# Six gate halves of the own rows: heads 0 and 2 to 6 instead of heads 1 to 6

**Profiler page.** One profiled execution on the slowest core, in us unless ns is written; L12 is line 12 of the kernel. 1 busy time (PEld: TensorE's weight loads), 2 busy tenths in 40 slices (PEclk: granted clock), 3 DMA queues, 4 the chain that ended last, 5 costly groups with the idle time before them and its releaser, 6 DMA issues.

```text
span 1232.8 us, 14345 instructions; the slowest of 8 cores (1216.7 to 1232.8 us)
## 1 busy us (share of the span) xinstructions
PE 1195.3 (97%) x5597; PEld 989.6 (80%) x5597; DVE 780.1 (63%) x856; ACT 501.6 (41%) x631; POOL 388.1 (31%) x238
## 2 busy tenths in 40 slices
PE   6989999999999999999999999999999999999986
PEld 5868888888888878878888888988878878878874
DVE  4765655565555659596576388941344565799878
ACT  4523334333243345253433326311143443657654
POOL 4536445454454445255302700102413233000000
PEclk9999999999999999999999999999999999999999
DMA  9655335453444498695532012105324454699993
GB/s 271 205 165 191 134 129 170 162 196 134 148 146 162 172 256 256 203 281 190 179 119 71 20 56 81 35 1 171 125 102 171 172 204 137 236 305 346 336 308 141
DMA packets 61011, 212.26 MB, mean 172 GB/s; under 512 B 7300, under 2 KB 7684, under 8 KB 50960
## 3 DMA queue, kind: packets, MB, share of 16 engines
q1 hardware_dynamic: 59632, 206.53, 50.4%
q10 hardware_dynamic: 1312, 4.81, 1.3%
HBM read 179.02 MB, written 32.24 MB: 171 GB/s over the span
## 4 chain that ended last, share of the span: by engine, by line
PE 79%; DMA 8%; DVE 8%; ACT 2%; POOL 2%; issue 1%; SPq 0%; DVEq 0%
PE banks L1076 9%; PE banks L1075 9%; PE banks L1077 9%; PE banks L408 8%; PE banks L409 7%; PE banks L410 7%; DMA mixer<-in_w_own 5%; PE banks L743 5%; PE banks L745 5%; PE banks L746 5%; PE banks L1661 2%; DVE x_transposed L376 2%; DMA own_weights<-d_sums 2%; PE banks L402 2%; POOL segments L229 1%
## 5 line engine op out<-in xcount | busy, mean ns | idle before, releaser
L229 POOL TENSOR_TENSOR segments<-raw,segments 128x1024 fp32r<-128x1024 f32 x25 | 70.3, 2823 | 219.5 <-ACT segments L224 191.2
L789 POOL TENSOR_TENSOR segments<-sums,segments 128x512 fp32r<-128x512 f32 x60 | 82.9, 1394 | 150.6 <-ACT segments L782 150.6
L1077 PE MATMUL banks<-x_transposed,segments 128*128 128x512 f32 x320 | 124.5, 389 | 0.0
L1076 PE MATMUL banks<-x_transposed,segments 128*128 128x512 f32 x320 | 124.5, 389 | 0.0
L1075 PE MATMUL banks<-x_transposed,segments 128*128 128x512 f32 x320 | 124.5, 389 | 0.0
L224 ACT CAST segments<-raw 128x1024 fp32r<-128x1024 f32 x56 | 58.3, 1048 | 138.1 <-DMA raw<-in_w_split 88.0
L408 PE MATMUL banks<-x_transposed,segments 128*128 128x512 f32 (+1 forms) x256 | 98.9, 387 | 11.0 <-DVE x_transposed L848 10.0
L936 ACT COPY mixer<-banks 128x512 f32<-128x512 f32 x60 | 35.3, 589 | 165.8 <-PE banks L1077 163.3
L1075 PE MATMUL banks<-mixer_parts,segments 128*128 128x512 f32 x240 | 94.5, 394 | 6.0 <-issue 4.2
L409 PE MATMUL banks<-x_transposed,segments 128*128 128x512 f32 (+1 forms) x256 | 97.5, 381 | 0.0
L410 PE MATMUL banks<-x_transposed,segments 128*128 128x512 f32 (+1 forms) x256 | 97.1, 379 | 0.0
(11 more groups left out here) (274 smaller groups left out, 2850.7 us busy)
## 6 DMA issues: line engine op xcount, KB each, us to landing
mixer<-in_w_own SPq DMA_DIRECT2D x36, 1024.0 KB, 16.2
raw<-in_w_split SPq DMA_DIRECT2D x57, 512.0 KB, 3.9
mixer<-in_w_ffn SPq DMA_DIRECT2D x42, 512.0 KB, 6.4
own_weights<-in_w_own SPq DMA_DIRECT2D x12, 1024.0 KB, 17.7
h_sums<-mixer SPq DMA_DIRECT2D x11, 1024.0 KB, 4.0
d_sums<-mixer SPq DMA_DIRECT2D x11, 1024.0 KB, 4.3
raw<-in_w_ffn SPq DMA_DIRECT2D x20, 512.0 KB, 4.2
own_weights<-h_sums SPq DMA_DIRECT2D x39, 256.0 KB, 4.6
```

Of the source, the lines that this page charges most:

```text
L229: nc.gpsimd.tensor_tensor(lo, raw[n % 2], hi, ALU.subtract).then_inc(w_split, 1)
L789: nc.gpsimd.tensor_tensor(lo, src, hi, ALU.subtract).then_inc(sem("f_split"), 1)
L1076: nc.tensor.matmul(bank, wh[:, c], BL[j][:, k, :], start=False, stop=False, skip_group_check=True)
L1077: last = nc.tensor.matmul(bank, wl[:, c], BH[j][:, k, :], start=False, stop=k == 3, skip_group_check=True)
```

**Timings so far.**

- time, median of 3 runs: 1235.34 us (1234.87 to 1235.73)
- time of the profiled execution: 1234.56 us
- its span on the slowest core (core 3): 1232.8 us; all cores 1216.7 to 1232.8 us
- TensorE (PE) busy: 1195.3 us, 97% of the span
- VectorE (DVE), ScalarE (ACT), GpSimd (POOL) busy: 63%, 41%, 31%
- granted TensorE clock: 0.992 to 0.998 on all cores
- the eight heads on core 3: from about 886 us to about 1070 us

**Task.**

```python
proj = x @ w_in + b_in
qk_a, v_a, o_a, i_a, f_a, qkv_b, gates = jnp.split(proj, SPLIT_IDX, axis=-1)
...
# stick-breaking attention, 8 heads: z = q.k, over all s < t
z = jnp.einsum("bhtd,bhsd->bhts", qb, kt) * scale
...
y_a = head_norm(h_a, mh_norm_g) * jax.nn.sigmoid(o_a)
g_a, g_b = jnp.split(gates, 2, axis=-1)
merged = sigmoid(g_a) * (y_a @ w_branch_a) + sigmoid(g_b) * (y_b @ w_branch_b)
return merged @ w_mix_out
```

**Patch.** The first gate half moves from behind head 1's scores to a place between head 0's query and head 0's scores; the other five stay behind the scores of heads 2 to 6. The pieces now run K0, Q0, four of the first half, K1, Q1, K2, Q2, four of the second half, and so on. With this the low parts of K1 and Q1 are made by GpSimd behind its start of the attention constants, those of the first half's first two pieces by VectorE ahead of the head norm (head_vector), and the gate biases are loaded behind Q1's piece. ScalarE copies K1 and Q1 in head 0, ahead of the sigmoid of head 0's scores. No computation is added or left out.

```diff
--- before.py
+++ after.py
@@ -51,14 +51,14 @@
 
 
 OWN_HALVES = 6
-HALF_HEAD = 1
+HALF_HEADS = [0, 2, 3, 4, 5, 6]
 B_K, B_Q, B_OWN = [], [], []
 N_SPLIT = B_KQ
 for _h in range(H_B):
     B_K.append(N_SPLIT)
     B_Q.append(N_SPLIT + 1)
     N_SPLIT += 2
-    if HALF_HEAD <= _h < HALF_HEAD + OWN_HALVES:
+    if _h in HALF_HEADS:
         B_OWN += range(N_SPLIT, N_SPLIT + 4)
         N_SPLIT += 4
 B_DVE = list(range(B_KA[1], B_V[1])) + B_OWN
@@ -1901,7 +1901,7 @@
 
 
         def half_of(h):
-            return h - HALF_HEAD if HALF_HEAD <= h < HALF_HEAD + OWN_HALVES else None
+            return HALF_HEADS.index(h) if h in HALF_HEADS else None
 
         def gate_half_tensor(pe, i):
 
@@ -2362,7 +2362,7 @@
 
             for n in range(B_KQ + 4, N_SPLIT):
                 load(sp, n)
-                if n == B_KQ + 5:
+                if n == B_Q[1]:
                     gate_biases(sp)
                     sp.dma_start(PT.rearrange("p (k n) -> p k n", k=2), p_t.rearrange("k p n -> p k n"))\
                         .then_inc(sem("x_or_p_in"), 16)
@@ -2405,10 +2405,10 @@
             pool.wait_ge(sem("p_lo"), H_A)
             lo_mix(pool, B_V[1])
             lo_mix(pool, B_V[1] + 1)
-            for n in range(B_V[1] + 2, B_KQ + 4):
+            for n in range(B_V[1] + 2, B_KQ + 2):
                 lo_mix(pool, n)
             at_start_pool(pool)
-            for h in range(2, H_B):
+            for h in range(1, H_B):
                 lo_mix(pool, B_K[h])
                 lo_mix(pool, B_Q[h])
 
@@ -2447,8 +2447,12 @@
                 qb_tensor(pe, h)
                 if h >= 1:
                     av_tensor(pe, h - 1)
+                if h == 0:
+
+                    pe.wait_ge(sem("num_evac"), 1)
+                    gate_half_tensor(pe, 0)
                 z_tensor(pe, h)
-                if half_of(h) is not None:
+                if h and half_of(h) is not None:
                     gate_half_tensor(pe, half_of(h))
             branch_a_tensor(pe, 0)
             flip_tensor(pe, H_B - 1)
@@ -2515,14 +2519,12 @@
                 if h == 0:
                     head_scalar(act)
                 k_scalar(act, h)
-                if h and B_K[h] + 4 < N_SPLIT:
+                if B_K[h] + 4 < N_SPLIT:
                     hi_mix(act, B_K[h] + 4)
                 if h == H_B - 1:
                     ya_hi(act, 0)
                     ya_hi(act, 1)
                 qb_scalar(act, h)
-                if h == 0:
-                    hi_mix(act, B_K[0] + 4)
                 if B_Q[h] + 4 < N_SPLIT:
                     hi_mix(act, B_Q[h] + 4)
                 if h == H_B - 1:
@@ -2531,10 +2533,13 @@
                     y_scalar(act, h - 1)
                 if h == 5:
                     yb_hi(act, 0)
+                if h == 0:
+                    hi_mix(act, B_K[1])
+                    hi_mix(act, B_Q[1])
                 keep_scalar(act, h)
                 if half_of(h) is not None:
                     for n in B_OWN[4 * half_of(h):4 * half_of(h) + 4]:
-                        if n + 4 < N_SPLIT:
+                        if B_Q[1] < n + 4 < N_SPLIT:
                             hi_mix(act, n + 4)
                     gate_scalar(act, half_of(h))
                     if half_of(h) == OWN_HALVES - 1:
@@ -2610,10 +2615,12 @@
             for k in range(KC - 2, KC):
                 ut_vector(dve, k)
             v_vector(dve, 1, range(TT))
+            for n in B_OWN[0:2]:
+                lo_dve(dve, n)
             head_vector(dve)
             for h in range(H_B):
                 own = B_OWN[4 * half_of(h):4 * half_of(h) + 4] if half_of(h) is not None else []
-                for n in own[0:2]:
+                for n in own[0:2] if h else []:
                     lo_dve(dve, n)
                 if h >= 1:
                     flip_vector(dve, h - 1)
@@ -2718,8 +2725,8 @@
     kq = []
     for h in range(H_B):
         kq += [ck_b[h:h + 1], cq_b[h:h + 1]]
-        if HALF_HEAD <= h < HALF_HEAD + OWN_HALVES:
-            kq.append(own[h - HALF_HEAD])
+        if h in HALF_HEADS:
+            kq.append(own[HALF_HEADS.index(h)])
     w_split = np.concatenate([rows(wv[:, 0:HALF], 2), columns(wif), ck[0:2], cq[0:1], ck[2:4], cq[1:4],
                               rows(wv[:, HALF:], 2), *kq])
```

**Forecast.** The prediction took TensorE to bound the heads, so that only its gaps count: a new gap of 2.7 us less 1.0 us gained makes 1.7 us slower, 1236.9 us, between 1234.7 and 1239.0 us.

**Effect.** New time over old: 1.0027, so close to no change.

| | before | changed |
|---|---|---|
| time, median, measured together | 1235.11 us (8 runs) | 1237.43 us (8 runs) |
| ratio to the kernel before | | 1.0027, 95% interval 1.0015 to 1.0039 |
| profiled execution | 1234.56 us | 1242.38 us |
| its span on the slowest core | 1232.8 us | 1240.7 us (core 3) |

The changed kernel is slower by 0.15 to 0.39%, that is 1.9 to 4.8 us. The forecast said 1236.9 us, 1.7 us slower and within 0.2%; the time came out in its range, and the loss somewhat above the forecast one. The ratios and the medians of the second group of experiments leave out executions in which a die ran slower at a lower granted clock, and in the first group every execution, those of the kernel before too, was of that kind (granted clocks of 0.84 to 0.95, 1292 to 1364 us), so that only the gaps of its traces are read.

A forecast was written before the change was run, and what follows sets the result against it.

The forecast's parts named there:

- TensorE is bound, only gaps count: In the heads: TensorE is almost without a gap, so reordered matmuls take the same time and only gaps count.
- The gain of 1.0 us: Heads: the 0.83 us wait before head 0's scores and one of six low-part waits, 0.16 us, go.
- The new gap ahead of head 1's keys: Head 1's keys: K1 ready at 908.8 us, TensorE done with head 0's scores at 906.1 us; gap 2.7 us.
- The later heads have the old pattern: Heads after head 1's keys: order as before, so no further gap is added to the sum.
- The sum: Whole kernel: 2.7 - 1.0 = 1.7 us slower, within 0.2% (2.5 us); 1236.9 us.

The follow-up runs named there:

- second group of experiments: Another chip, with times: changed kernel again 1237.1 us, its gate biases early 1235.8 us, its K1 and Q1 in a side place 1234.4 us; kernel before 1235.3 us.
- first group: Changed kernel again, with gate biases early, with K1 and Q1 in a side place, with both; read by gaps only: 4.1, 2.6, 0.9, 0.95 us.

**Why the prediction was right in its time, and where a step of it missed.**

K0, K1 and K2 are the weight pieces of the keys of heads 0, 1 and 2, Q1 that of head 1's query; hi and lo are the high and the low part made of a piece. The mean over the eight cores is meant where nothing else is said.

The main cause: the gate half in head 0 takes four places in the order of the pieces, so that K1, which had been loaded and split ahead of the heads, could only be loaded once a raw buffer came free in head 0. TensorE stood 1.4 to 2.8 us, 1.9 us on average, ahead of head 1's keys. When K1 and Q1 alone were loaded into a buffer of their own, this gap and nearly all of a second one behind it went, and the cores' mean span fell from 1.7 us above the kernel before to 1.0 us below it.

- **TensorE is bound, only gaps count.** Right in the main. The cores' spans moved with TensorE's gaps in all three kernels timed: gaps +1.0, +0.8 and -0.8 us against the kernel before, mean spans +1.7, +0.9 and -1.0 us. But a gap cost more than its length where the granted clock fell behind it, as it did on three of eight cores in the first trace of the changed kernel and on one in another: some 1.5 us on each. The kernel before had no such fall in its heads. The forecast had no term for this.
- **The gain of 1.0 us.** Right. The 0.83 us between head 0's query and its scores stood on all eight cores before and on none after, since the gate half covers them. With K1 and Q1 in a buffer of their own, which keeps this gain and drops the new gaps, the mean span came out 1.0 us below the kernel before.
- **The new gap ahead of head 1's keys, forecast at 2.7 us.** The mechanism was right link for link: evacuation of K0, hi and lo of the half's third piece, load, hi and lo of K1. The size was off by one term. From that third piece's lo to K1's hi the forecast took 4.9 us, from another load in the steady pattern; on the slowest core it took 3.8 us (901.33 - 897.52). The other terms held: 2.35 us for the lo on GpSimd, where 2.36 us was forecast. On the slowest core the gap was 1.7 us; in another trace it reached 4.2 us on one core.
- **"The later heads have the old pattern."** This is the step that failed. The forecast followed K1 and stopped. K2's raw load waits for K1's low part, so it left late, at 904.8 us on the slowest core, and stood behind 1.6 MB of gate biases and p, which the change had moved behind Q1's load. K2's hi came 10.5 us later; the next piece through the buffer was late too, and its hi stands ahead of head 1's query in ScalarE's program. Head 1's scores waited 3.75 us on the slowest core, 0.2 to 2.5 us on three other cores, and not at all on the other four. With the biases loaded early, where they delay nothing, this second gap was on none of the eight cores in either of two traces. The mean span was then 0.9 us above the kernel before in place of 1.7 us, a difference that is not clear of noise.
- **The sum.** Forecast 2.7 - 1.0 = +1.7 us. The time was 1237.43 us against 1236.9 us, and that it came so close is in part luck. The term that was too big (1.9 us in place of 2.7 us) and the one that was left out (the second gap, 0.9 us) nearly cancelled; with 0.5 us for the lower clock and 0.1 us for longer waits in later heads, the eight heads of the first trace took 2.4 us more than before (163.4 against 161.0 us). By the ratio of the times, +0.27% (0.15 to 0.39%), the loss was some 3.3 us, about twice the forecast one.
- **The slowest core.** Its span was 7.9 us longer than that of the slowest core before. In its heads it lost 8.6 us: 7.1 us of gaps more (1.7 us ahead of head 1's keys, 3.75 us ahead of its scores, two waits of 1.45 us in place of 0.16 us in later heads, less the 1.0 us gained) and 1.5 us of lower clock. But it had come to the heads 2.9 us sooner, and what follows them took 2.0 us longer. Such differences lie between any two cores: the eight cores of that execution came to the heads at 888 to 899 us. That a delay on some cores only weighs more in the slowest core's time than in the mean is likely, and was not shown apart from this.
- **What stays open.** How the loss is shared between the two gaps: K1 in a buffer of its own removes both, and the worth of early biases in time was not clear of noise. Why the queue took 7.5 us on one core and 13.4 us on another for the same loads. Why the clock fell behind some gaps and not behind others as long. And on single cores of several traces, the kernel before among them, one or two of the later heads' waits for a low part were 1.45 us in place of 0.16 us; this was not followed up.

**What to carry to other kernels.**

Filling a hole in the busiest engine moves the hole along the stream that feeds it: work taken to the front takes places in the order of loads, and what stood there loses its lead. Follow the displaced piece, and then the next piece through the same buffer, until one has slack again; each link hands its delay on, and a bulky load that was moved out of the first one's way can stand in the second one's. Where the time is that of the slowest of several cores, look at the gap on every core, not at one. And look at the granted clock right behind a new gap: here a fall of a few us at four places added some 1.5 us each.

**What the runs showed that was not expected.**

The same four loads took quite different times on the cores of one execution: p landed 7.5 us after its issue on core 5 and 13.4 us on core 3, while in the kernel before it was 7.4 to 8.7 us on all eight. A second trace of the changed kernel had 8.1 to 10.7 us on another chip. With the biases early it was 5.7 to 8.4 us in two traces. The late place puts these loads right behind K1's and Q1's, which were themselves in the queue at that moment. With K1 and Q1 in their side place and the biases late it was 6.6 to 8.9 us in one trace, which speaks for this as a reason, but 6.1 to 10.9 us in another, so that it is not shown.

The granted clock fell to its lower level right behind a gap of 1.8 us on one core and stayed up behind one of 2.8 us on another core of the same execution. Each fall cost some 1.5 us, as much as many of the gaps themselves.
